# Expert results accumulated in memory by scatters, experts in turn from four groups

### Which function is being tuned?

```python
def hier_moe(h, w_rg, b_rg, w_re, b_re, w_eg, w_eu, w_ed):          # h: 768 x 1024
...
    weights = pg_top * pe_top                                       # 768 x 2
    gidx = g_sel * EXPERTS_PER_GROUP + e_sel                        # both experts in one group of 8
    gate = jnp.sum(jax.nn.one_hot(gidx, N_EXPERTS, dtype=jnp.float32) * weights[..., None], axis=1).astype(h.dtype)
    out = jnp.zeros_like(h)
    for e in range(N_EXPERTS):                                      # 32
        a = jax.nn.silu(h @ w_eg[e]) * (h @ w_eu[e])
        out = out + gate[:, e:e + 1] * (a @ w_ed[e])
    return out
...
    x = x + mix @ w_out                                             # x1 in the kernel
    hm = rmsnorm(x, norm_moe).reshape(B * S, D_MODEL)
    x = x + hier_moe(hm, w_rg, b_rg, w_re, b_re, w_eg, w_eu, w_ed).reshape(B, S, D_MODEL)
    return x
...
        return rmsnorm(x, norm_final)
```

### What does the change do?

The experts are taken as 0, 8, 16, 24, 1, 9 and so on. x1 is stored to sum_d before the expert stage. ScalarE scales each expert's result by the weight of its row (y_w, from a second table slot_w) as it copies it out of PSUM, and GpSimd scatters it with an add into sum_d. The two experts of a row belong to one group and so stand at least four turns apart. The last norm reads sum_d alone. The weights reach the slots by a product of one-hot rows in float32, with the table of the overflow rows; GpSimd copies one more column for each expert; the loop has two turns of 12 experts in place of four of 6.

```diff
-        LOOPED = 4
-        FIRST, TURN = 2, 2 * WRING
+        LOOPED = 2
+        FIRST, TURN = 2, 12
 
         def first_tiles(eng_fori, body):
 
 
             def one(e):
-                body(e, e % 2, e // 2, e % WRING, e // WRING)
+                body(e, e % 2, e // 2, e % WRING, e // WRING, e // NGRP, e % NGRP)
 
             for e in range(FIRST):
                 one(e)
             with eng_fori(0, LOOPED) as turn:
                 for c in range(FIRST, FIRST + TURN):
-                    body(turn * TURN + c, c % 2, turn * WRING + c // 2, c % WRING, turn * 2 + c // WRING)
+                    body(turn * TURN + c, c % 2, turn * (TURN // 2) + c // 2, c % WRING, turn * (TURN // WRING) + c // WRING,
+                         turn * (TURN // NGRP) + c // NGRP, c % NGRP)
             for e in range(FIRST + LOOPED * TURN, NE):
                 one(e)
 
         def later(r, u, n):
 
             return (r + n) % WRING, u + (r + n) // WRING
+
+        def expert_at(i, g, n):
+
+            return (g + n) % NGRP * EPG + i + (g + n) // NGRP
...
+                if s.kind == "h2T" and s.half == 0:
+
+                    evac_done(sp, E_, find(kind="ts", dest=("out", 3), i=s.i)[0].job)
+                    sp.dma_start(sum_d[s.i * P:(s.i + 1) * P, :], x1[:, s.i, :]).then_inc(x1_out, 16)
+
...
-            def take_idx(e, p, ring):
+            def take_idx(e, p, ring, slot):
 
                 pool.wait_ge(xt_mm, e + (1 - ring))
-                pool.tensor_copy(x_idx[:, p:p + 1], slot_xy[:, 0, bass.ds(e, 1)]).then_inc(x_copied, 1)
+                pool.tensor_copy(x_idx[:, p:p + 1], slot_x[:, bass.ds(slot, 1)]).then_inc(x_copied, 1)
                 pool.wait_ge(x_copied, e - 1)
                 pool.sem_inc(x_ready, 1)
 
@@ -969,16 +983,22 @@
                                         bass.IndirectOffsetOnAxis(ap=x_idx[:, p:p + 1].bitcast(U32), axis=0),
                                         bounds_check=T - 1, oob_is_err=False).then_inc(x_gathered[p], 16)
 
-            def scatter(e, p, k):
-
-                if not (isinstance(k, int) and k == 0):
+            def scatter(e, p, k, ring, slot):
+
+                if isinstance(e, int) and e == 0:
+                    pool.wait_ge(w_evac, 1)
+                    pool.wait_ge(x1_out, 16 * NT)
+                if not (isinstance(e, int) and e < ring):
                     pool.wait_ge(y_out[p], k * 16)
-                pool.tensor_copy(y_idx[:, p:p + 1], slot_xy[:, 1, bass.ds(e, 1)]).then_inc(y_copied, 1)
-                pool.wait_ge(y_copied, e + 1)
+                    pool.sem_inc(y_free, 1)
+                pool.tensor_copy(y_idx[:, p:p + 1], slot_x[:, bass.ds(slot, 1)]).then_inc(y_copied, 1)
+                pool.tensor_copy(y_w[:, p:p + 1], slot_w[:, bass.ds(slot, 1)]).then_inc(y_copied, 1)
+                pool.wait_ge(y_copied, e * 2 + 2)
                 pool.wait_ge(y_done, e + 1)
                 pool.sem_inc(y_ready, 1)
-                pool.indirect_dma_start(y_d, bass.IndirectOffsetOnAxis(ap=y_idx[:, p:p + 1].bitcast(U32), axis=0),
-                                        m_y[:, p, :], None, bounds_check=2 * T - 1, oob_is_err=False).then_inc(y_out[p], 16)
+                pool.indirect_dma_start(sum_d, bass.IndirectOffsetOnAxis(ap=y_idx[:, p:p + 1].bitcast(U32), axis=0),
+                                        m_y[:, p, :], None, bounds_check=T - 1, oob_is_err=False,
+                                        compute_op=ALU.add).then_inc(y_out[p], 16)
 
...
-            def tile(e, p, k, r, u):
+            def tile(e, p, k, r, u, i, g):
                 if ahead(e, 4):
-                    take_idx(e + 4, p, 2)
+                    take_idx(e + 4, p, 2, expert_at(i, g, 4))
                     gather(p)
-                scatter(e, p, k)
+                scatter(e, p, k, 2, expert_at(i, g, 0))
 
             first_tiles(pool.Fori, tile)
-            pool.wait_ge(over_evac, 1)
 
             def beyond_tile(e, j, k, u):
-                take_idx(e, 0, 1)
+                take_idx(e, 0, 1, e)
                 gather(0)
-                scatter(e, 0, k)
-
+                scatter(e, 0, k, 1, e)
+
+            pool.wait_ge(y_out[1], NE // 2 * 16)
             n_over = beyond(pool, beyond_tile)
             pool.wait_ge(y_out[0], (n_over + NE // 2) * 16)
-            pool.wait_ge(y_out[1], NE // 2 * 16)
             pool.sem_inc(results_in, 1)
...
-            def result(e, p, k):
+            def result(e, p, k, ring):
                 act.wait_ge(y_mm, e + 1)
-                if not (isinstance(k, int) and k == 0):
+                act.wait_ge(y_copied, e * 2 + 2)
+                if not (isinstance(e, int) and e < ring):
                     act.wait_ge(y_out[p], k * 16)
                 for half in range(2):
-                    ins = act.activation(m_y[:, p, half * 512:(half + 1) * 512], psum[B_Y[half]][:, :], ACT.Copy)
+                    ins = act.activation(m_y[:, p, half * 512:(half + 1) * 512], psum[B_Y[half]][:, :], ACT.Copy,
+                                         scale=y_w[:, p:p + 1])
                 ins.then_inc(y_done, 1)
 
...
-            pe.wait_ge(over_hot_done, 1)
+            pe.wait_ge(w_hot_done, 1)
             for j in range(2 * NT):
-                ins = pe.matmul(psum[B_Y[0]][:, 0:2 * OEVEN], row_hot[:, j, :], over_hot[:, j, :, :].rearrange("p a n -> p (a n)"),
+                ins = pe.matmul(psum[B_AT[1]][:, 0:LATE], row_hot[:, j, :].bitcast(F32), w_hot[:, j, :],
                                 start=j == 0, stop=j == 2 * NT - 1)
-            ins.then_inc(over_mm, 1)
-
-            def tile(e, p, k, r, u):
+            ins.then_inc(w_mm, 1)
+
+            def tile(e, p, k, r, u, i, g):
                 if ahead(e, 1):
                     gate_up("front", e + 1, 1 - p, later(r, u, 1)[0], 2)
+                if isinstance(e, int) and e == 1:
+                    pe.wait_ge(w_evac, 1)
...
-                mark(dve.scalar_tensor_tensor(val[:, :, :], spread(rk[:, :, :], 2), float(P), pairs(iota_xy), ALU.is_ge, ALU.mult))
+                mark(dve.scalar_tensor_tensor(val[:, :, :], rk[:, :, :], float(P), iota_x[:, :, :], ALU.is_ge, ALU.mult))
+                mark(dve.scalar_tensor_tensor(w_kept[:, :, :], rk[:, :, :], float(P), pair_w[:, :, :], ALU.is_lt, ALU.mult))
+                mark(dve.scalar_tensor_tensor(w_over[:, :, :], rk[:, :, :], float(P), pair_w[:, :, :], ALU.is_ge, ALU.mult))
                 link(dve.tensor_tensor(slot_is[:, :, :], lanes(2 * NT, OEVEN), spread(o_at[:, :, :], OEVEN), ALU.is_equal))
-                dve.tensor_tensor(over_hot[:, :, :, :], twice(slot_is[:, :, :], OEVEN), across(val[:, :, :], OEVEN),
-                                  ALU.mult).then_inc(over_hot_done, 1)
+                mark(dve.tensor_tensor(w_hot[:, :, NE + OEVEN:LATE], slot_is[:, :, :], spread(val[:, :, :], OEVEN), ALU.mult))
+                mark(dve.tensor_tensor(w_hot[:, :, 0:NE], pairs(hot), spread(w_kept[:, :, :], NE), ALU.mult))
+                settle()
+                dve.tensor_tensor(w_hot[:, :, NE:NE + OEVEN], slot_is[:, :, :], spread(w_over[:, :, :], OEVEN),
+                                  ALU.mult).then_inc(w_hot_done, 1)
...
-            def overflow_table():
-
-                dve.wait_ge(over_mm, 1)
-                b_ = psum[B_Y[0]]
-                link(dve.tensor_scalar(tab0[:, :, 0:OEVEN], halves(b_, OEVEN), 0.0, float(SKIP), ALU.is_equal, ALU.mult))
-                dve.scalar_tensor_tensor(slot_xy[:, :, NE:SLOTS], halves(b_, OEVEN)[:, :, 0:OVER], -1.0, tab0[:, :, 0:OVER],
-                                         ALU.add, ALU.add).then_inc(over_evac, 1)
+            def late_table():
+
+                dve.wait_ge(w_mm, 1)
+                b_ = psum[B_AT[1]]
+                over = b_[:, NE + OEVEN:NE + OEVEN + OVER]
+                link(dve.tensor_scalar(tab0[:, 0:OVER], over, 0.0, float(SKIP), ALU.is_equal, ALU.mult))
+                link(dve.scalar_tensor_tensor(slot_x[:, NE:SLOTS], over, -1.0, tab0[:, 0:OVER], ALU.add, ALU.add))
+                dve.tensor_copy(slot_w[:, :], b_[:, 0:SLOTS]).then_inc(w_evac, 1)
 
...
             sp.wait_ge(results_in, 1)
             for i in range(NT):
-                for j in range(2):
-                    sp.dma_start(y_pair[:, i, j, :], y_d[j * T + i * P:j * T + (i + 1) * P, :]).then_inc(pair_in[i], 16)
+                sp.dma_start(x_sum[:, i, :], sum_d[i * P:(i + 1) * P, :]).then_inc(sum_in[i], 16)
...
             for i in range(NT):
-                act.wait_ge(sum_done, i + 1)
-                act.activation(junk3[:, :], x1[:, i, :], ACT.Square, accum_out=ss[:, i:i + 1]).then_inc(sq3, 1)
+                act.wait_ge(sum_in[i], 16)
+                act.activation(junk3[:, :], x_sum[:, i, :], ACT.Square, accum_out=ss[:, i:i + 1]).then_inc(sq3, 1)
                 act.wait_ge(sq3, i + 1)
                 act.activation(std[:, i:i + 1], ss[:, i:i + 1], ACT.Sqrt, scale=1.0 / D, bias=eps[:, 0:1]).then_inc(std3, 1)
 
...
-            for step in range(NT + 1):
```

(124 more changed lines are left out.)

### What does the profiler show before the change?

How to read it: one execution, slowest core, us unless ns; L and a number is a source line. 1 busy time by engine, 2 the same in 40 slices (tenths; PEclk the granted TensorE clock), 3 DMA queues, 4 the chain that set the end, 5 groups by cost and what they waited for, 6 DMA issues and landing times.

```text
span 1282.5 us, 18554 instructions
## 1 busy us (share of the span) xinstructions
PE 1185.2 (92%) x7302; PEld 1070.8 (83%) x7302; DVE 643.9 (50%) x1057; ACT 602.7 (47%) x998; POOL 331.8 (26%) x225
## 2 busy tenths in 40 slices
PE   7999999998999999999999999999699999999960
PEld 6999899888878878899999999999687887777750
DVE  4201512436653443355302021435788998888857
ACT  5333644645644444133212213123477887787843
POOL 0221112123203111131112023210244465444520
PEclk9999999998999999999999999999799999999995
DMA  6441101124102021112121222501889999999817
GB/s 221 166 140 34 33 14 42 51 78 120 50 1 68 1 66 34 34 46 60 47 66 42 66 75 66 186 34 39 332 319 374 365 363 348 369 351 363 338 61 295
DMA packets 93575, 184.53 MB, mean 144 GB/s; under 512 B 17385, under 2 KB 68989, under 8 KB 85310
## 3 DMA queue, kind: packets, MB, share of 16 engines
q1 hardware_dynamic: 82606, 167.43, 36.9%
q0 software_dynamic: 10896, 16.08, 3.5%
HBM read 179.72 MB, written 28.65 MB: 162 GB/s over the span
## 4 chain that ended last, share of the span: by engine, by line
PE 71%; ACT 9%; DVE 8%; DMA 6%; issue 4%; SPq 0%; POOL 0%; POOLq 0%; ACTq 0%; DVEq 0%
PE bank L1297 11%; PE bank L1299 11%; PE bank L1298 11%; DMA raw_gu<-in_w_exp_up 5%; PE bank L1364 5%; PE bank L1365 5%; PE bank L1366 5%; PE bank L1498 3%; PE bank L1500 3%; PE bank L1499 3%; PE bank L1445 2%; PE bank L1376 2%; ACT w_hi L1041 1%; PE bank L1398 1%; PE bank L1485 1%
## 5 line engine op out<-in xcount | busy, mean ns | idle before, releaser
L913 POOL TENSOR_TENSOR w_lo<-raw,w_hi 128x2048 fp32r<-128x2048 f32 (+2 forms) x34 | 140.6, 4136 | 598.2 <-ACT w_hi L1041 453.0
L1297 PE MATMUL bank<-hT_hi,w_hi 128*128 128x384 f32 (+1 forms) x592 | 202.6, 342 | 2.5 <-POOL w_lo L913 1.8
L1299 PE MATMUL bank<-hT_hi,w_lo 128*128 128x384 f32 (+1 forms) x592 | 199.6, 337 | 0.0
L1298 PE MATMUL bank<-hT_lo,w_hi 128*128 128x384 f32 (+1 forms) x592 | 199.4, 337 | 0.0
L1931 DVE TENSOR_TENSOR lo_gu<-raw_gu,hi_gu 128x2048 fp32r<-128x2048 f32 x64 | 146.3, 2287 | 4.7 <-ACT hi_gu L1030 4.5
L1030 ACT ACTIVATE hi_gu<-raw_gu 128x2048 fp32r<-128x2048 f32 x64 | 122.5, 1918 | 51.0 <-issue 51.0
L1364 PE MATMUL bank<-w_hi,hT_hi 128*128 128x256 f32 x432 | 124.8, 289 | 0.0
L1365 PE MATMUL bank<-w_lo,hT_hi 128*128 128x256 f32 x432 | 122.1, 283 | 0.0
L1366 PE MATMUL bank<-w_hi,hT_lo 128*128 128x256 f32 x432 | 122.1, 283 | 0.0
L1297 PEld LDWEIGHTS bank<-hT_hi,w_hi 128*128 128x128 f32 (+1 forms) x592 | 112.1, 189 | 6.3 <-issue 5.2
L1298 PEld LDWEIGHTS bank<-hT_lo,w_hi 128*128 128x128 f32 (+1 forms) x592 | 112.1, 189 | 0.3
(11 more groups left out here) (301 smaller groups left out, 2626.0 us busy)
## 6 DMA issues: line engine op xcount, KB each, us to landing
raw_gu<-in_w_exp_gate SPq DMA_DIRECT2D x32, 1024.0 KB, 11.2
raw_gu<-in_w_exp_up SPq DMA_DIRECT2D x32, 1024.0 KB, 13.7
raw_down<-in_w_exp_down SPq DMA_DIRECT2D x32, 1024.0 KB, 15.4
raw<-in_w_in SPq DMA_DIRECT2D x25, 1024.0 KB, 5.6
y_pair<-y_d SPq DMA_DIRECT2D x12, 512.0 KB, 8.5
raw<-in_w_in SPq DMA_DIRECT2D x8, 512.0 KB, 5.5
raw<-in_w_proj_b SPq DMA_DIRECT2D x4, 1024.0 KB, 5.1
raw<-in_w_out SPq DMA_DIRECT2D x4, 1024.0 KB, 5.6
```

Source lines behind the costliest of these rows:

```text
L913: pool.tensor_tensor(w_lo[:, g % 2, 0:kb, 0:n], raw[:, g % 2, 0:kb, 0:n], w_hi[:, g % 2, 0:kb, 0:n].bitcast(F32), ALU.subtract).then_inc(w ...
L1297: pe.matmul(out, l_hi, r_hi, start=j == 0, stop=False)
L1298: pe.matmul(out, l_hi, r_lo, start=False, stop=False)
L1299: ins = pe.matmul(out, l_lo, r_hi, start=False, stop=j == n - 1)
```

### How fast was the old version?

| | |
|---|---|
| median of 3 runs | 1280.27 us (1277.06 to 1283.28) |
| profiled execution, its own time | 1284.23 us |
| its span in the trace | 1282.5 us |
| PE busy | 1185.2 us (92%) |
| DVE busy | 643.9 us (50%) |
| ACT busy | 602.7 us (47%) |
| POOL busy | 331.8 us (26%) |
| DMA packets | 93575, 184.53 MB |
| HBM read, written | 179.72 MB, 28.65 MB |

### Did it help?

Slower: a run takes 2.0% more time than it did.

The changed kernel took 1306.17 us (median of 4 runs, 1303.16 to 1307.57) against 1281.58 us before (4 runs, 1277.06 to 1283.28): a ratio of 1.0201, 95% interval 1.0176 to 1.0226. It is slower by 1.8 to 2.3%, and past the upper end of the predicted range of 1269 to 1304 us.

The account below looks back on a forecast made before the run. The weight stream and TensorE run almost abreast in the expert stage, so added DMA work stretches it. Terms: -13 (tail) + 3 (landing wait) + 12 (destination read) + 2 (table) + 1 (copy) = +5 us, so 1285 us, range 1269 to 1304.

Parts of the forecast that it names:

- the term for the destination's read: Expert stage: each adding scatter also reads its rows of the sum; up to 17 us come back, 12 counted.
- The tail: After the last scatter: half the loads and fewer VectorE sums, about 13 us less; GpSimd's wait for landing, about 3 back.
- The table of weights and the second copy on GpSimd: Longer table before the first down product adds about 2 us; the GpSimd copy ScalarE waits for, say 1 us.
- The two other ways: Alternatives: the destination read overlaps the write, about 1273 us; or an accumulated row is several times dearer, past 1300 us.
- A read that overlaps with the write and costs nothing: Strongest way to the other side: inside the transfer the destination read costs the stage nothing; about 1273 us.
- A time above 1300 us: Outcome forecast were an accumulated row in the scatters several times dearer.

### Why was the prediction wrong?

**Main cause.** The expert stage grew, because GpSimd's scatters now add. An adding scatter takes the DMA engines twice as long for each row: in the traces a packet of one row (4096 bytes) takes 159 ns plain and 327 ns with the add. The rows of an expert, 48 of 128 slots on average, fill the low slots, and so the low partitions, and their packets keep only some of the 16 engines at work. Those engines fall behind, and each weight load, which is spread over all engines, ends with the slowest. With the add taken out the changed kernel went from 1306.17 to 1275.48 us, 30.7 us less. With the add kept, but the same rows spread over the partitions, it took 1269.55 us. With two plain scatters in place of one that adds it took 1306.63 us.

That the load is uneven shows in the packets in flight, although the records do not name the engine. The last scatter but one (48 rows, when no weight load is left) never had more than 10 row packets in flight and took 3.50 us; spread over the partitions it had up to 20 and took 1.72 us. From 940 to 1208 us at most nine packets of any kind were in flight for 8.7% of the time before, 15.9% after, and 0.9% with the rows spread. The Trainium skill, "DMA: Bandwidth & Descriptors", section "The descriptor swizzle", says that in a 128-partition transfer partitions 0 to 63 belong to eight of the engines. It says so of an ordinary transfer; taken over to the scatters, the mean of 18.4 us would be 36.8 us on those eight, an estimate. The counts of packets in flight agree with it in that about half the engines serve the rows.

**The step that failed** was the term for the destination's read: "17 us if it costs as much again", of which 12 were counted, since the stage was not wholly bound by DMA. As engine time it was right: the queue of the gathers and scatters rose from 34.9 to 53.3 us, its packet time as a mean over 16 engines. But a mean over 16 engines was taken for the most by which the stage could grow. The add cost 30.7 us, 2.6 times the 12 and more than the bound of 17. Sign, mechanism (an extra pass for each row in a stage that runs abreast with its weight stream) and place were forecast; the size was not. The trace of the kernel before held a hint: the DMA share was 0.95, yet the chain of waits ran through a weight load seven times in the stage, for 9.5 to 10.9 us each. After the change the share in the same 40 us fell to 0.89 while such pieces grew to as much as 15.6 us.

**A term that the sum did not have** is TensorE's clock. From 940 to 1208 us TensorE was idle for 9.3 us before and 26.6 us after, most of it in waits for the activations' second part (m_aT_lo), which ScalarE and VectorE deliver late when they themselves have waited for weights. After such waits, of 2.40 us at 1033 us for one, the granted clock fell from 1.00 to 0.50 (2.4 to 1.2 GHz), for about 17 of the 268 us in all; in the kernel before it stayed at 1.00. TensorE did 1139 instructions for 1257 in that stretch, as if 25 us were missing: 17 us of it is idle time, and the other 8 us, an estimate, is the lower clock. Without the add, and with the rows spread, the clock of that stretch is 1.00 again. So the lower clock is part of what the add cost, by way of the waits.

**The tail** was put at 13 us less with 3 back, since GpSimd now waits for its last scatter to land: net 10. From ScalarE's last copy of a result to the end it went from 39.2 to 29.5 us, 9.7 us less. Without the add it was 27.8 us, 11.4 less; the last scatter took 4.48 us to land with the add and 2.58 us without.

**The table of weights and the second copy on GpSimd** were put at 3 us together. Without the add the last copy of a result came 3.2 us later than before, but that the numbers meet is luck. The first copy of a result came only 0.5 us later (945.3 for 944.8 us), where 2 us were forecast. And 1.8 us lie in the last down product, which took longer because the granted clock was 0.50 from 1241.6 us on, after TensorE had waited 1.87 us, while it was 1.00 in the kernel before. ScalarE's scaling and its wait for GpSimd's copy are no part of the loss: without them the changed kernel took 1306.7 us for 1306.17.

**The order of the experts** with the loop of twelve was given no price, and had none: with these two alone changed, the kernel before took 1283.57 us for 1281.95, ratio 1.0005 (0.9989 to 1.0021).

**The two other ways.** A read that overlaps with the write and costs nothing, at 1273 us, did not come; the kernel whose scatters do not add took 1275.48 us, near that figure. A time above 1300 us was tied to an accumulated row several times dearer. The time came with a row only twice as dear, so not for the reason given.

The parts add up in the two traces: -11.4 us in the tail without the add, +3.2 us ahead of it, and for the add +27.8 us in the stage and +1.7 us in the tail, +21.3 us in all, for spans of 1303.8 and 1282.5 us. The medians are 24.6 us apart, since the profiled execution of the kernel before was slower than its median (1284.23 for 1281.58 us) and that of the changed kernel a little faster (1305.61 for 1306.17).

### What carries over to other kernels?

Price a DMA by its load on the busiest engine, not by the mean share. Where only some partitions of an indirect transfer hold real rows, the mean is no upper bound: look for weight loads that land late while the mean share is below one. Then look at TensorE's granted clock, since the waits can lower it and so cost twice. Here an accumulating scatter was worth two plain ones, so it pays only where the engines have room. Before taking such a change back, spread the partially filled slots over the partitions: here that turned a loss of 2.0% into a gain of 0.8%.

### What did the runs show of the hardware?

- The add's read of its destination shows in no count of bytes: the software queue (gathers and scatters) moved 12.62 MB with it and 12.61 MB without. It shows in time alone: 53.3 us for 34.8 as a mean over 16 engines, and 327 ns for 159 as the usual time of one row's packet. The HBM lines of the two pages, before and then after, hide it too:

```profile
HBM read 179.72 MB, written 28.65 MB: 162 GB/s over the span
```

```profile
HBM read 176.57 MB, written 31.80 MB: 160 GB/s over the span
```

  The 3.15 MB less read and the 3.15 MB more written are the tail's second set of tiles and the store of x1; the 6.3 MB of rows that the adds read are not in it.
- An adding scatter costs about what two plain ones do: the queue took 53.3 us with one that adds and 51.6 us with two that do not, and the kernel 1306.17 us and 1306.63 us.
- A scatter alone on the engines, at the end of the stage, landed in 4.48 us with the add, in 3.71 us with the add and its rows spread, and in 2.58 us without the add.
- Slots are not equal: with the same rows, bytes and instructions in the expert stage, the place of the rows in the partitions moved the kernel by 36.6 us, the down weights' landing from 17.5 to 10.6 us, and a scatter of 48 rows from 3.50 to 1.72 us.
- TensorE's granted clock fell from 1.00 to 0.50 (1.2 GHz) after waits of TensorE for late weights: as a mean it was 0.97 from 940 to 1208 us with the add, and 1.00 before, without the add, and with the rows spread.
